# Running a tile's second FFN beside the next tile's mixer, with S5 work moved from VectorE to GpSimd

## The edit

Five things. (1) The second FFN and the final norm of tile t-1 become a generator (`finalize_gen`) of 32 items. (2) In each tile's phase the mixer of tile t is interleaved with that generator and then with the first FFN of tile t+1: three items after each part of the mixer, or two and one in turn in the first and the last phase, where only one of them exists. x of tile t+2 is loaded when tile t has been stored. (3) The mixer's normed input has a tile of its own (`hbm`), and `mixer_gen` yields once more, behind its norm. (4) The two combinations (`s5x`) and the six small operations of the carry go from VectorE to GpSimd; the carry comes ahead of the four products. (5) The scratch of the rotation is bf16 (`s5tb`), `stt` has three slots instead of four. Hunks that only rename tiles are left out.

```diff
@@ -175,8 +175,9 @@
 
         xbs = [sb("xb%d" % i, [128, DC, T], F32) for i in range(2)]
         hb = sb("hb", [128, DC, T], BF16)
+        hbm = sb("hbm", [128, DC, T], BF16)
         sq = sb("sq", [128, 4, T], BF16)
-        stt_ = sb("stt", [128, 4, T], F32)
+        stt_ = sb("stt", [128, 3, T], F32)
         sta = sb("sta", [128, 2, T], F32)
         act = sb("act", [128, FC, T], BF16)
         ms = sb("ms", [128, 12, T], BF16)
...
@@ -188,7 +189,8 @@
         abuf = sb("abuf", [128, 4, 30 + T], BF16)
         co = sb("co", [128, 4, T], F32)
         u32 = sb("u32", [128, 4, T], F32)
-        s5t = sb("s5t", [128, 4, T], F32)
+        s5tb = sb("s5tb", [128, 2, T], BF16)
+        s5v = sb("s5v", [128, 2, T], F32)
         s5w = sb("s5w", [128, 2, T], F32)
         s5x = sb("s5x", [128, 4, T], BF16)
         ctab = sb("ctab", [128, 16, TF], F32)
...
@@ -427,12 +430,14 @@
             P.op("act", lambda e: e.activation(out=dst[:, 1, :], in_=dst[:, 0, :], func=AF.Exp, scale=-0.5),
                  reads=[t_dst[0]], writes=[t_dst[1]])
 
-        def norm_to_h(gi, xb, t_x, dst, t_dst):
+        def norm_to_h(gi, xb, t_x, dst, t_dst, hdst=None, t_hdst=None):
+            hdst = hb if hdst is None else hdst
+            t_hdst = t_h if t_hdst is None else t_hdst
             rms_stats(lambda c: xb[:, c, :], t_x, DC, D, dst, t_dst)
             for c in range(DC):
                 P.op("dve", lambda e, c=c: e.scalar_tensor_tensor(
-                    out=hb[:, c, :], in0=xb[:, c, :], scalar=g_ap(gi, c), in1=dst[:, 1, :],
-                    op0=ALU.mult, op1=ALU.mult), reads=[t_x[c], t_dst[1]], writes=[t_h[c]])
+                    out=hdst[:, c, :], in0=xb[:, c, :], scalar=g_ap(gi, c), in1=dst[:, 1, :],
+                    op0=ALU.mult, op1=ALU.mult), reads=[t_x[c], t_dst[1]], writes=[t_hdst[c]])
 
         def ffn_gen(gi, xb, t_x, sbase, bbase):
             norm_to_h(gi, xb, t_x, sta, t_sta)
...
@@ -537,10 +542,11 @@
         def mixer_gen(ti, xb, t_x):
             seq_start = (ti % TPS == 0)
             seq_end = (ti % TPS == TPS - 1)
-            norm_to_h(1, xb, t_x, stt_, t_st)
+            norm_to_h(1, xb, t_x, stt_, t_st, hbm, t_hm)
             if seq_start:
                 for c in range(4):
                     P.op("dve", lambda e, c=c: e.memset(abuf[:, c, 0:30], 0.0), writes=[t_halo[c]])
+            yield
             for m, pair in enumerate(WIN_PAIRS):
                 slot = need_small(22 + m)
                 for o2, oc in enumerate(pair):
...
@@ -549,9 +555,9 @@
                     def mm(e, slot=slot, o2=o2, b=b):
                         for kc in range(DC):
                             ins = e.matmul(pB[b][:], lhsT=ws[:, slot, (o2 * 8 + kc) * 128:(o2 * 8 + kc + 1) * 128],
-                                           rhs=hb[:, kc, :], start=(kc == 0), stop=(kc == DC - 1))
+                                           rhs=hbm[:, kc, :], start=(kc == 0), stop=(kc == DC - 1))
                         return ins
-                    P.op("pe", mm, reads=t_ws2[slot] + t_h, writes=[t_pB[b]])
+                    P.op("pe", mm, reads=t_ws2[slot] + t_hm, writes=[t_pB[b]])
                     if 4 <= oc < 8:
                         c = oc - 4
                         P.op("act", lambda e, b=b, c=c: e.activation(out=ms[:, SIG[c % 2], :], in_=pB[b][:], func=AF.Sigmoid),
...
@@ -611,35 +617,35 @@
                 cT, sT, rT = tabs(uc)
                 first = seq_start and f == 0
                 if not first:
-                    vr0 = s5t[:, 2, :].rearrange("p (a b) -> p a b", a=4)[:, :, 0]
-                    vi0 = s5t[:, 3, :].rearrange("p (a b) -> p a b", a=4)[:, :, 0]
+                    vr0 = s5v[:, 0, :].rearrange("p (a b) -> p a b", a=4)[:, :, 0]
+                    vi0 = s5v[:, 1, :].rearrange("p (a b) -> p a b", a=4)[:, :, 0]
                     D_(lambda e: e.tensor_tensor(out=vr0, in0=vr0, in1=carry[:, uc, 0:4], op=ALU.add), [t_s5t[2], t_carry[uc]], [t_s5t[2]])
                     D_(lambda e: e.tensor_tensor(out=vi0, in0=vi0, in1=carry[:, uc, 4:8], op=ALU.add), [t_s5t[3], t_carry[uc]], [t_s5t[3]])
                 D_(lambda e: e.tensor_tensor_scan(out=wr, data0=rT, data1=vr, initial=0.0, op0=ALU.mult, op1=ALU.add), [t_s5t[2], t_tab], [t_s5w[0]])
                 D_(lambda e: e.tensor_tensor_scan(out=wi, data0=rT, data1=vi, initial=0.0, op0=ALU.mult, op1=ALU.add), [t_s5t[3], t_tab], [t_s5w[1]])
-                G_(lambda e: e.tensor_tensor(out=s5p[:, 0, :], in0=wr, in1=cT, op=ALU.mult), [t_s5w[0], t_tab], [t_s5p[0]])
-                G_(lambda e: e.tensor_tensor(out=s5p[:, 1, :], in0=wi, in1=sT, op=ALU.mult), [t_s5w[1], t_tab], [t_s5p[1]])
-                G_(lambda e: e.tensor_tensor(out=s5p[:, 2, :], in0=wi, in1=cT, op=ALU.mult), [t_s5w[1], t_tab], [t_s5p[2]])
-                G_(lambda e: e.tensor_tensor(out=s5p[:, 3, :], in0=wr, in1=sT, op=ALU.mult), [t_s5w[0], t_tab], [t_s5p[3]])
-
-            def combos(si):
-                uc, f = steps[si]
-                xs = 2 * (si % 2)
-                xr, xi = s5x[:, xs, :], s5x[:, xs + 1, :]
-                D_(lambda e: e.tensor_tensor(out=xr, in0=s5p[:, 0, :], in1=s5p[:, 1, :], op=ALU.subtract), [t_s5p[0], t_s5p[1]], [t_s5x[xs]])
-                D_(lambda e: e.tensor_tensor(out=xi, in0=s5p[:, 2, :], in1=s5p[:, 3, :], op=ALU.add), [t_s5p[2], t_s5p[3]], [t_s5x[xs + 1]])
                 last = seq_end and f == NF - 1
                 if not last:
                     wr1 = s5w[:, 0, :].rearrange("p (a b) -> p a b", a=4)[:, :, TF - 1]
                     wi1 = s5w[:, 1, :].rearrange("p (a b) -> p a b", a=4)[:, :, TF - 1]
                     er4 = rEr[:, 4 * uc:4 * uc + 4]
                     ei4 = rEi[:, 4 * uc:4 * uc + 4]
-                    D_(lambda e: e.tensor_tensor(out=ctmp[:, 0, :], in0=wr1, in1=er4, op=ALU.mult), [t_s5w[0], t_tab, t_ctmp], [t_ctmp])
-                    D_(lambda e: e.tensor_tensor(out=ctmp[:, 1, :], in0=wi1, in1=ei4, op=ALU.mult), [t_s5w[1], t_tab, t_ctmp], [t_ctmp])
-                    D_(lambda e: e.tensor_tensor(out=ctmp[:, 2, :], in0=wi1, in1=er4, op=ALU.mult), [t_s5w[1], t_tab, t_ctmp], [t_ctmp])
-                    D_(lambda e: e.tensor_tensor(out=ctmp[:, 3, :], in0=wr1, in1=ei4, op=ALU.mult), [t_s5w[0], t_tab, t_ctmp], [t_ctmp])
-                    D_(lambda e: e.tensor_tensor(out=carry[:, uc, 0:4], in0=ctmp[:, 0, :], in1=ctmp[:, 1, :], op=ALU.subtract), [t_ctmp], [t_carry[uc]])
-                    D_(lambda e: e.tensor_tensor(out=carry[:, uc, 4:8], in0=ctmp[:, 2, :], in1=ctmp[:, 3, :], op=ALU.add), [t_ctmp], [t_carry[uc]])
+                    G_(lambda e: e.tensor_tensor(out=ctmp[:, 0, :], in0=wr1, in1=er4, op=ALU.mult), [t_s5w[0], t_tab, t_ctmp], [t_ctmp])
+                    G_(lambda e: e.tensor_tensor(out=ctmp[:, 1, :], in0=wi1, in1=ei4, op=ALU.mult), [t_s5w[1], t_tab, t_ctmp], [t_ctmp])
+                    G_(lambda e: e.tensor_tensor(out=ctmp[:, 2, :], in0=wi1, in1=er4, op=ALU.mult), [t_s5w[1], t_tab, t_ctmp], [t_ctmp])
+                    G_(lambda e: e.tensor_tensor(out=ctmp[:, 3, :], in0=wr1, in1=ei4, op=ALU.mult), [t_s5w[0], t_tab, t_ctmp], [t_ctmp])
+                    G_(lambda e: e.tensor_tensor(out=carry[:, uc, 0:4], in0=ctmp[:, 0, :], in1=ctmp[:, 1, :], op=ALU.subtract), [t_ctmp], [t_carry[uc]])
+                    G_(lambda e: e.tensor_tensor(out=carry[:, uc, 4:8], in0=ctmp[:, 2, :], in1=ctmp[:, 3, :], op=ALU.add), [t_ctmp], [t_carry[uc]])
+                G_(lambda e: e.tensor_tensor(out=s5p[:, 0, :], in0=wr, in1=cT, op=ALU.mult), [t_s5w[0], t_tab], [t_s5p[0]])
+                G_(lambda e: e.tensor_tensor(out=s5p[:, 1, :], in0=wi, in1=sT, op=ALU.mult), [t_s5w[1], t_tab], [t_s5p[1]])
+                G_(lambda e: e.tensor_tensor(out=s5p[:, 2, :], in0=wi, in1=cT, op=ALU.mult), [t_s5w[1], t_tab], [t_s5p[2]])
+                G_(lambda e: e.tensor_tensor(out=s5p[:, 3, :], in0=wr, in1=sT, op=ALU.mult), [t_s5w[0], t_tab], [t_s5p[3]])
+
+            def combos(si):
+                uc, f = steps[si]
+                xs = 2 * (si % 2)
+                xr, xi = s5x[:, xs, :], s5x[:, xs + 1, :]
+                G_(lambda e: e.tensor_tensor(out=xr, in0=s5p[:, 0, :], in1=s5p[:, 1, :], op=ALU.subtract), [t_s5p[0], t_s5p[1]], [t_s5x[xs]])
+                G_(lambda e: e.tensor_tensor(out=xi, in0=s5p[:, 2, :], in1=s5p[:, 3, :], op=ALU.add), [t_s5p[2], t_s5p[3]], [t_s5x[xs + 1]])
 
             def mmy_op(si):
                 uc, f = steps[si]
...
@@ -761,8 +767,17 @@
                     op0=ALU.mult, op1=ALU.mult), reads=[t_x[c], t_sta[1]], writes=[t_x[c]])
             cols = slice(ti * T, (ti + 1) * T)
             out_toks.append(P.dma("sp", lambda e, cols=cols, xb=xb: e.dma_start(out=oT_v[:, :, cols], in_=xb[:]), reads=t_x))
-
-        def interleave(gm, ga, pattern):
+            if ti + 2 < ntiles:
+                load_x(ti + 2)
+            yield
+
+        def chain(*gens):
+            for g in gens:
+                if g is not None:
+                    for _ in g:
```

(66 more changed lines are left out.)

## The program it belongs to

```
x1 = x  + 1/2 swiglu(rmsnorm(x),  ffn1)          # w1, w3: 1024 x 2816, w2: 2816 x 1024
p  = rmsnorm(x1) @ w_in                          # 1536 columns: value, gate, u (512 each)
a  = rmsnorm(silu(layernorm(causal_conv31(value * sigmoid(gate)))))
s  = S5(u): a complex diagonal recurrence, 32 groups of 64 states, then D*u, gelu, a gated unit, rmsnorm
x2 = x1 + concat(a, s) @ w_out
x3 = x2 + 1/2 swiglu(rmsnorm(x2), ffn2)
```

## Where the time went without the edit

| | |
|---|---|
| time, median of 2 runs | 9396.54 us |
| the profiled execution's own time, and its span | 9055.54 us, 9053.8 us |
| cores, fastest and slowest span | 8953.9, 9053.8 us |
| TensorE busy | 5922.2 us, 65% |
| VectorE busy | 4282.2 us, 47% |
| GpSimd busy (weight DMA issues among it) | 3264.6 us, 36% |
| ScalarE busy | 1667.7 us, 18% |
| TensorE idle before the w2 matmuls, for DMA wb | 855.9 us |
| TensorE idle before the w1 matmuls, for DMA ws | 391.1 us |
| small weight DMA, issue to landing, median | 5.9 us |
| big weight DMA, issue to landing, median | 6.4 us |
| granted TensorE clock, slowest core | 0.832 |

### One profiled run, no edit

How to read it: one execution, slowest core, us unless ns; L and a number is a source line. 1 busy time by engine, 2 the same in 40 slices (tenths; PEclk the granted TensorE clock), 3 DMA queues, 4 the chain that set the end, 5 groups by cost and what they waited for, 6 DMA issues and landing times.

```text
span 9053.8 us, 99579 instructions; the slowest of 8 cores (8953.9 to 9053.8 us)
## 1 busy us (share of the span) xinstructions
PE 5922.2 (65%) x32512; PEld 2465.1 (27%) x32512; DVE 4282.2 (47%) x7415; ACT 1667.7 (18%) x2538; POOL 3264.6 (36%) x3708
## 2 busy tenths in 40 slices
PE   0275767658677675767768576775867767576736
PEld 0032322223223232323223232232322323232212
DVE  5536272543626345272643627255362734527272
ACT  0021221212112121211212122121211212121121
POOL 0035152432525234252432515244252523425252
PEclk9987888878788887887888798877878888788868
DMA  0253745446464554645445363544646454464605
GB/s 16 45 84 63 116 63 90 83 67 106 65 100 73 81 90 66 113 66 89 81 75 100 62 117 60 91 82 66 108 68 104 72 84 87 63 112 66 97 22 90
DMA packets 361960, 721.53 MB, mean 80 GB/s; under 512 B 37616, under 2 KB 37616, under 8 KB 361328
## 3 DMA queue, kind: packets, MB, share of 16 engines
q0 software_dynamic: 327168, 646.07, 46.3%
q1 hardware_dynamic: 34288, 69.08, 2.4%
HBM read 1327.37 MB, written 33.55 MB: 150 GB/s over the span
## 4 chain that ended last, share of the span: by engine, by line
PE 43%; DMA 16%; POOL 12%; DVE 11%; issue 10%; ACT 6%; DVEq 0%; POOLq 0%; ACTq 0%; SPq 0%
PE pA L465 10%; PE pA L446 10%; PE pA L449 9%; DMA wb<-wbig 9%; DMA ws<-wsmall 7%; PE pS L485 5%; PE pB L551 3%; DVE hb L433 3%; POOL s5p L623 3%; PE pB L728 3%; POOL s5p L622 2%; POOL s5p L620 2%; POOL s5p L621 2%; DVE s5w L618 1%; PE pS L422 1%
## 5 line engine op out<-in xcount | busy, mean ns | idle before, releaser
L465 PE MATMUL pA<-act,wb 128*128 128x512 bf16 x5632 | 1472.8, 426 | 908.9 <-DMA wb<-wbig 855.9
L386 POOL DMA_DIRECT2D ws<-wsmall x1760 | 943.6, 543 | 2776.0 <-PE pA L449 1661.8
L446 PE MATMUL pA<-hb,ws 128*128 128x512 bf16 x5632 | 1512.4, 417 | 660.1 <-DMA ws<-wsmall 391.1
L449 PE MATMUL pA<-hb,ws 128*128 128x512 bf16 x5632 | 1409.3, 395 | 0.0
L456 DVE TENSOR_TENSOR act<-pA,stmp 128x512 bf16<-128x512 f32 x704 | 480.1, 691 | 1580.9 <-ACT stmp L454 1457.1
L465 PEld LDWEIGHTS pA<-act,wb 128*128 128x128 bf16 x5632 | 589.6, 107 | 1767.6 <-issue 1288.9
L620 POOL TENSOR_TENSOR s5p<-s5w,ctab 128x512 f32<-128x512 f32 x256 | 493.0, 1926 | 1541.6 <-DVE s5w L618 1541.6
L446 PEld LDWEIGHTS pA<-hb,ws 128*128 128x128 bf16 x5632 | 561.4, 104 | 1490.2 <-issue 1035.5
L469 DVE SCALAR_TENSOR_TENSOR xb<-pA,xb 128x512 f32<-128x512 f32 x256 | 177.0, 691 | 1451.6 <-PE pA L465 1451.6
L449 PEld LDWEIGHTS pA<-hb,ws 128*128 128x128 bf16 x5632 | 575.4, 102 | 749.3 <-issue 199.5
L454 ACT ACTIVATE stmp<-pA 128x512 bf16<-128x512 f32 x704 | 412.0, 595 | 1446.4 <-PE pA L449 1406.6
(11 more groups left out here) (160 smaller groups left out, 5975.5 us busy)
## 6 DMA issues: line engine op xcount, KB each, us to landing
ws<-wsmall POOLq DMA_DIRECT2D x1760, 256.0 KB, 5.9
wb<-wbig POOLq DMA_DIRECT2D x512, 352.0 KB, 6.4
xb<-xT SPq DMA_DIRECT2D x16, 2048.0 KB, 10.6
oT<-xb SPq DMA_DIRECT2D x16, 2048.0 KB, 6.9
xb<-sc SPq DMA_DIRECT2D x1, 1280.0 KB, 7.0
xb<-cq SPq DMA_DIRECT2D x1, 512.0 KB, 3.7
cw_s<-cw SPq DMA_DIRECT2D x1, 62.0 KB, 7.0
aq_s<-aq SPq DMA_DIRECT2D x1, 24.0 KB, 1.6
```

The lines of the kernel that those rows point to most:

```text
L386: P.dma("pool", lambda e, hh=hh, slot=slot, piece=piece: e.dma_start(out=ws[:, slot, hh * 1024:(hh + 1) * 1024], in_=wsm_d[piece][:, hh * ...
L446: e.matmul(pA[b][:], lhsT=ws[:, slot, kc * 128:(kc + 1) * 128], rhs=hb[:, kc, :], start=(kc == 0), stop=(kc == DC - 1))
L449: ins = e.matmul(pA[b + 1][:], lhsT=ws[:, slot, 1024 + kc * 128:1024 + (kc + 1) * 128], rhs=hb[:, kc, :], start=(kc == 0), stop=(kc == DC ...
L465: ins = e.matmul(pA[b][:], lhsT=wb[:, slot, fc * 128:(fc + 1) * 128], rhs=act[:, fc, :], start=(fc == 0), stop=(fc == FC - 1))
```

## Expected

A loop within each S5 step, through the late-issued third weight piece, was to bound the kernel at 27.5 us a step; fourteen phases 8,960, start 550, first/last phases 740, last FFN 190: 10,440 profiled, 10,550 timed, range 9,600 to 11,400.

## On the chip

Run time went up by 14.1%.

The changed kernel takes 10366.0 us, the median of 11 runs (10301.31 to 10524.83), against 9240.22 us, the median of 10 runs of the kernel before on the same chips: a ratio of 1.1405, 95% interval 1.1367 to 1.1444. The profiled execution took 10259.83 us, against 9055.54 us before.

A forecast was written before the change was run, and what follows sets the result against it.

The forecast's parts named there:

- the sum: Whole kernel: fourteen full phases 8,960 us, start 550, first and last phases 740, last FFN 190; 10,440 us in a profile.
- a loop of dependencies: S5 stage: third piece issued behind the step's combinations, next scans behind its product; about 29 us, with overlap 27.5.
- the steps with w2 pieces: S5 steps whose FFN items use w2 pieces, from a ring of two: about 36 us each, 2.7 in a full phase.
- The hidden FFN: Second FFN of a tile, no longer run alone: some 190 of a tile's 540 us removed, an estimate.
- The moved work: GpSimd in each S5 step: two combinations 3.0 us and six small carry operations 2 us, added to the loop.
- the share of the convolution: Convolution and GELU share in the loop of one S5 step: 1.5 us, an estimate.
- issue and landing: Weight piece's DMA in the loop of one S5 step: 7.0 us, 8.4 for four issues before.
- overlap: Reduction of the S5 step's loop from about 29 us to 27.5 us.
- A full phase: One tile's phase: 13.3 x 27.5 + 2.7 x 36 = 462, norms 25, norm and w_in 65, tail 85; near 640 us.
- the rest of the run: Outside the fourteen full phases: start 550 us, first and last phases 740, last FFN 190.
- the norms inside: Norms that run inside a full phase: 25 us of its 640.
- The strongest rival: Pieces land early, GpSimd's work sets about 17 us a step, phase near 425, about 7,700 us; faster by over 2%: 0.13.

## Afterwards

### Why the prediction was right

The change runs a tile's second FFN beside the next tile's mixer, three FFN items after each S5 step instead of two, and moves two combinations and six small carry operations a step from VectorE to GpSimd. 10,550 us were forecast, 9,600 to 11,400; 10366.0 us were measured, 12% to 14% more than before; the sum was 10,440 us for a profiled execution, and that took 10259.83 us.

**The main cause is a loop of dependencies that the change closes within one S5 step.** GpSimd issues the weight DMAs in line with its arithmetic, the ring for small pieces (those of w1 and w3 in an FFN) has three slots, and item n issues piece n+2. With three items in a step, the third needs a piece that is issued in the same step, behind GpSimd's products and combinations; and the next scans stand in VectorE's order behind the product of that third item. The step was forecast at 27.5 us from the kernel before; one turn took 27.7 us in the trace, and the eleven such steps of a tile 27.1 on average. When the only thing changed was that GpSimd issues a slot's next DMA ahead of its S5 work, these steps fell to 18.8 us, which is 91 of the 99 us that the S5 stage of a tile lost, and the profiled time fell from 10259.83 to 8766.67 us. The same edit in the kernel before, which gives two items to a step, shortened its steps with small pieces by 0.4 us only and took off 562 us, nearly all in the steps with w2 pieces, for which TensorE's wait fell from 855.9 to 262.5 us. So 931 us of the 1,204 us that the change costs go with the late issue, and 273 us remain with the early one.

The profiled times (us) of the kernels with and without each part:

| | ring filled late, as before | ring filled early |
|---|---|---|
| kernel before | 9055.54 | 8493.48 |
| the moved work alone | 9610.09 | not run |
| the schedule alone (with its other small edits) | 9277.48 | 8878.01 |
| both, the change | 10259.83 | 8766.67 |

- **The hidden FFN.** The second FFN no longer runs alone, as forecast; alone it took 165 us a tile, not the 190 estimated (a figure that the sum does not use). More than that was given back inside: the S5 stage of a tile, first to last scan, took 452 us instead of 272, for 45 items between its scans instead of 30. The scheduling alone made the kernel 222 us slower.
- **The moved work.** The forecast put 5 us of it into the loop. Putting it back on VectorE gave 982 us, in the old schedule it cost 555 us, and in the new one with the ring filled early it gained 111 us. So in the new schedule GpSimd's load by itself is not the cause; GpSimd was busy for 48% of the changed S5 stage. VectorE's relief of 820 us bought nothing while the loop was closed, as VectorE waited in the same loop. In the old schedule the 555 us lie in the later steps of a stage and none in its first five, in which TensorE is busy for 71 of 80 us anyway.
- **The terms of the sum.** Forecast against one turn of the chain of waits: scans and carry 4.6 against 4.4 us, four products 6.2 against 5.3, combinations 3.0 against 2.4, the share of the convolution 1.5 against 2.6, issue and landing 7.0 against 6.2, the item's matmuls 5.3 against 5.2, SiLU and product 1.5 against 1.6. The terms add up to 29.1 us, and no row gave the 1.6 us taken off for overlap: that the step came out within 1% is in part luck, as an under-sized convolution met over-sized products, combinations and landing. Steps with w2 pieces were forecast at 36 us and took 35 on average. A full phase was forecast at 640 us and took 626; the rest of the run at 1,480 and took 1,489.
- **What the sum did not have.** In each full phase one step of the changed kernel takes 63 us: TensorE and ScalarE wait while the finished tile is normed and stored, its buffer is loaded with the tile after the next, and that tile's norm runs, all between two scans. The sum gave 25 us for the norms inside, some 5 to 10 too few for this step, and the other steps, a little shorter than forecast, made up for it. The timeline of that step (start us, us, engine or queue, line, operation):

```profile
5026.84 5.39 DVE L765 SCALAR_TENSOR_TENSOR xb<-xb,gains_s,sta 128x512 f32<-128x512 f32 x8 [20.98 <-ACT sta L430]
5032.31 0.38 SPq L769 DMA_DIRECT2D oT<-xb  x1
5039.31 0.37 SPq L756 DMA_DIRECT2D xb<-xT  x1
5048.41 4.27 ACT L423 ACTIVATE sq<-xb 128x512 bf16<-128x512 f32 x8 [21.69 <-DMA xb<-xT]
...
5054.98 5.39 DVE L438 SCALAR_TENSOR_TENSOR hb<-xb,gains_s,sta 128x512 bf16<-128x512 f32 x8 [22.76 <-ACT sta L430]
...
5060.62 1.22 DVE L624 TENSOR_TENSOR_SCAN s5w<-rtab,s5v 128x512 f32<-128x512 f32 x1
```

The store takes 7.0 us (issued at 5032.31, the load at 5039.31) and the load 9.1 us before its first use. In the kernel before, x of the next tile was loaded while the mixer's norm and its w_in product ran. This step is as long with the ring filled early (66 us), so it is a part of the 273 us that stay; the 16 us of store and load alone would be some 225 us in 14 phases, an estimate. The steps with w2 pieces, 29 us there, may be another part. How the 273 us divide was not tried.

- **The other side.** The strongest rival, that the pieces land early enough and the time is about 7,700 us, named the right condition: with the pieces issued early the time did fall, but to 8758.35 us. The steps with small pieces took 18.8 us, near the 17 it gave; the rest is those two kinds of steps. (Its terms give a phase of 16 x 17 + 175 = 447 us, which fits the 7,700 us; the 425 us it states does not.) With its pieces issued early the change beat the kernel before as it was by 289 us, but not the kernel before with its pieces issued early too, 8493.48 us. A ring of four slots, which would have met the condition without moving an issue, was not tried.

### What to carry to other kernels

Before giving more work to each step of an interleave, count what a step consumes against how far ahead the ring is filled: if a step uses more pieces than were issued before its own compute, the whole latency of issue, landing and matmul joins the chain that each step waits for. Where one queue both computes and issues DMAs, put the issue as early as its slot is free, not where the next piece is asked for; here that one placement was worth 1,493 us of 10,260 with three items a step, and 562 us of 9,056 with two. And work moved to an engine that is 36% busy is not free when the engine's queue lies in a loop: look at who waits for it, not at its share.

### What the hardware showed unexpectedly

GpSimd's first product of a step took 1926 ns on average in the kernel before, where it starts beside VectorE's second scan, which reads two SBUF tiles. It took 1289 ns after the change, where the carry comes first and the scan is over. VectorE's first addition of the rotation fell from 1333 to 722 ns, as only short carry operations of GpSimd now run beside it. The bf16 scratch is not the reason: with the moved work put back on VectorE and the bf16 kept, the two took 1931 and 1337 ns. Where long operations still meet, both lengthen: VectorE's subtraction took 1.56 us beside a product and 0.69 us without, the product after it 1.71 instead of 1.26 us. The timeline of such a meeting in the changed kernel:

```profile
5066.18 1.27 POOL L639 TENSOR_TENSOR s5p<-s5w,stab 128x512 f32<-128x512 f32 x1
5066.43 1.56 DVE L613 TENSOR_TENSOR s5v<-s5tb 128x512 f32<-128x512 bf16 x1
5067.40 1.71 POOL L640 TENSOR_TENSOR s5p<-s5w,ctab 128x512 f32<-128x512 f32 x1
```

VectorE's subtraction ends 0.54 us after the first product does, and the second product ends 1.12 us after the subtraction: each starts in earnest when the other is done. The Trainium skill, page "SBUF — State Buffer", section "Who interferes with whom", says that a VectorE instruction with two SBUF inputs and a GpSimd instruction that reads SBUF contend, and that the one that comes second is blocked for the whole instruction of the first; this trace agrees, with the lengths just given.

A 128x4 operation on GpSimd takes 0.20 us when it follows another on GpSimd, but the first of a step (L632) took 875 ns on average. In the step of the timeline it runs beside VectorE's second scan and ends with it (5062.95 and 5062.96 us), so it is the same meeting in small. The six of a step take about 3.0 us instead of the 2 us estimated, and the first of these 3.0 us lies under the scan.
